# Retention scores of a transformer's mixers: two heads in one group, and a new order of tasks

**Profiler page.** One profiled execution on the slowest core, in us unless ns is written; L12 is line 12 of the kernel. 1 busy time (PEld: TensorE's weight loads), 2 busy tenths in 40 slices (PEclk: granted clock), 3 DMA queues, 4 the chain that ended last, 5 costly groups with the idle time before them and its releaser, 6 DMA issues.

```text
span 1421.4 us, 20354 instructions
## 1 busy us (share of the span) xinstructions
PE 1372.1 (97%) x8145; PEld 1207.7 (85%) x8145; DVE 1014.8 (71%) x1019; ACT 780.8 (55%) x790; POOL 77.8 (5%) x93
## 2 busy tenths in 40 slices
PE   6998999999999999999999999999999999999996
PEld 6987999998988879999989878788888888888874
DVE  5887654567456796555574477888888888888887
ACT  4674444444555444444445544437777767767763
POOL 2000000001000000000000000038000000000000
PEclk9999999999999999999999999999999999999998
DMA  9544666674454456666744443479999999999991
GB/s 272 159 149 121 175 180 190 191 225 130 159 173 139 126 178 190 191 181 179 237 151 138 162 153 106 163 270 323 370 356 362 330 358 359 342 357 374 354 316 58
DMA packets 238851, 317.99 MB, mean 224 GB/s; under 512 B 10544, under 2 KB 141744, under 8 KB 238640
## 3 DMA queue, kind: packets, MB, share of 16 engines
q1 hardware_dynamic: 234048, 300.52, 64.1%
q0 software_dynamic: 4720, 16.32, 4.0%
HBM read 314.70 MB, written 2.10 MB: 223 GB/s over the span
## 4 chain that ended last, share of the span: by engine, by line
PE 82%; DVE 9%; ACT 5%; DMA 1%; issue 1%; POOL 0%; SPq 0%; DVEq 0%; ACTq 0%
PE ps L1808 25%; PE ps L1810 24%; PE ps L1809 24%; DVE w_lo L1080 2%; ACT w_hi L620 1%; PE ps L2208 1%; PE ps L2227 1%; PE ps L2455 1%; DMA lg_all<-in_decay_bwd_dram 1%; DVE w_lo L1662 1%; PE ps L1849 1%; PE ps L2394 1%; ACT scr L900 1%; DVE x L1116 1%; DMA raw<-in_w_in_dram 1%
## 5 line engine op out<-in xcount | busy, mean ns | idle before, releaser
L1080 DVE TENSOR_TENSOR w_lo<-raw,w_hi 128x2048 fp32r<-128x2048 f32 x126 | 287.9, 2290 | 177.3 <-ACT w_hi L620 151.3
L620 ACT ACTIVATE w_hi<-raw 128x2048 fp32r<-128x2048 f32 x99 | 188.6, 1908 | 115.4 <-PE ps L1810 112.9
L1808 PE MATMUL ps<-xt_hi,w_hi 128*128 128x256 f32 x848 | 240.2, 283 | 0.0
L1809 PE MATMUL ps<-xt_lo,w_hi 128*128 128x256 f32 x848 | 239.9, 283 | 0.0
L1810 PE MATMUL ps<-xt_hi,w_lo 128*128 128x256 f32 x848 | 239.9, 283 | 0.0
L1662 DVE TENSOR_TENSOR w_lo<-raw,w_hi 128x2048 fp32r<-128x2048 f32 (+1 forms) x65 | 143.6, 2216 | 29.0 <-ACT w_hi L984 28.9
L1808 PEld LDWEIGHTS ps<-xt_hi,w_hi 128*128 128x128 f32 x848 | 162.6, 192 | 1.5 <-issue 0.7
L1809 PEld LDWEIGHTS ps<-xt_lo,w_hi 128*128 128x128 f32 x848 | 162.7, 192 | 0.9
L1810 PEld LDWEIGHTS ps<-xt_hi,w_lo 128*128 128x128 f32 x848 | 162.7, 192 | 0.0
L1808 PE MATMUL ps<-w_hi,xt_hi 128*128 128x512 f32 (+2 forms) x448 | 160.6, 359 | 1.6 <-DVE scr L1454 1.5
L1810 PE MATMUL ps<-w_hi,xt_lo 128*128 128x512 f32 (+2 forms) x448 | 156.6, 350 | 0.0
(11 more groups left out here) (440 smaller groups left out, 2644.0 us busy)
## 6 DMA issues: line engine op xcount, KB each, us to landing
raw<-in_moe_w_dram SPq DMA_DIRECT2D x144, 512.0 KB, 5.7
raw<-in_w_in_dram SPq DMA_DIRECT2D x99, 512.0 KB, 4.8
scr<-in_moe_w_dram SPq DMA_DIRECT2D x90, 512.0 KB, 7.2
raw<-in_ffn_w_dram SPq DMA_DIRECT2D x66, 512.0 KB, 4.8
scr<-in_moe_w_dram SPq DMA_DIRECT2D x54, 384.0 KB, 5.3
raw<-in_w_gate_dram SPq DMA_DIRECT2D x22, 512.0 KB, 4.0
raw<-in_w_up_dram SPq DMA_DIRECT2D x22, 512.0 KB, 5.3
raw<-in_w_down_dram SPq DMA_DIRECT2D x22, 512.0 KB, 4.4
```

Source lines behind the costliest of these rows:

```text
L620: A_(w_hi[:, slot, :], raw[:, slot, :], ACT.Copy).then_inc(hi_ready, 1)
L1080: TTo(w_lo[:, slot, :], raw[:, slot, :], w_hi[:, slot, :].bitcast(F32), ALU.subtract).then_inc(lo_ready, 1)
L1808: MM(dst, a_hi, b_hi, start=start, stop=False)
L1809: MM(dst, a_hi, b_lo, start=False, stop=False)
```

**Timings so far.**

| what | value |
|---|---|
| time, median of 3 runs | 1423.04 us (1421.91 to 1423.48) |
| span of the profiled execution | 1421.4 us |
| TensorE matmul busy | 1372.1 us (97%) |
| VectorE busy | 1014.8 us (71%) |
| ScalarE busy | 780.8 us (55%) |
| first mixer, from its first retention scores to the attention product | 433.07 to 486.18 us |
| split of a unit, ScalarE (L620) / VectorE (L1080), each | 1.91 / 2.29 us |
| decay of a pair of heads: table load, exponentials (ScalarE), mask (VectorE) | 1.28, 1.70, 1.23 us |
| decay weights of one head (VectorE, four steps) | 1.06 us |
| gate eviction, each of two banks (VectorE, L1454) | 0.69 us |
| centring of four heads (L1517 to L1519) | 2.6 us |
| normalising and gating of four heads (L1176 to L1534) | 3.4 us |
| variance of four heads (L1523, L1524) | 1.4 us |

**Task.**

```python
def hybrid_mixer(h, w_in, b_gate, sink_logits, decay_fwd, decay_bwd, w_o_attn, w_o_ret, w_out):
    q_a, k_a, v_a, q_r, k_r, v_r, g_f, g_b, gate_logits = split_columns(h @ w_in, IN_SIZES)
    y_attn = windowed_gqa(q_a, k_a, v_a, sink_logits) @ w_o_attn
    y_ret = bidirectional_retention(q_r, k_r, v_r, g_f, g_b, decay_fwd, decay_bwd) @ w_o_ret
    gates = jax.nn.sigmoid(gate_logits + b_gate)
    merged = gates[..., :D_MODEL] * y_attn + gates[..., D_MODEL:] * y_ret
    return merged @ w_out

def retention_one_direction(q, k, v, log_gamma, include_diag):
...
    qk = jnp.einsum('bnqhd,bnkhd->bnhqk', qc, kc) * intra_decay
    intra = jnp.einsum('bnhqk,bnkhe->bnqhe', qk, vc)
...
    return (intra + cross).reshape(B, S, H, dv)
...
    n_f = head_group_norm(y_f).reshape(B, S, RET_V_WIDTH).astype(g_f.dtype)
    n_b = head_group_norm(y_b).reshape(B, S, RET_V_WIDTH).astype(g_b.dtype)
    return jax.nn.silu(g_f) * n_f + jax.nn.silu(g_b) * n_b
```

**Patch.** A score step now takes two heads: their four matmuls alternate between the two heads' row groups and result banks, and the pair is announced once. VectorE's weights of one head become a step of their own (`ret_w`). The second half of the list is rewritten: the weights and the products of two heads stand next to each other, decay 1 stands ahead of unit 12, the last products stand after unit 16, and the centring of the second four heads, the transposes of the first four and the second variance stand ahead of unit 18. The step tables get the new name (not shown).

```diff
-          ("decay", 0), ("unit", 12), ("ret_s", 0), ("decay", 1), ("ret_s", 1), ("unit", 13), ("ret_pv", 0), ("ret_s", 2),
-          ("decay", 2), ("unit", 14), ("ret_pv", 1), ("ret_s", 3), ("unit", 15), ("ret_pv", 2), ("ret_s", 4),
-          ("sigmoid", 0), ("ret_pv", 3), ("ret_mean", 0), ("unit", 16), ("ret_var", 0), ("ret_s", 5), ("ret_pv", 4),
-          ("unit", 17), ("ret_norm", 0), ("ret_s", 6), ("ret_pv", 5), ("ret_s", 7), ("unit", 18), ("ret_pv", 6),
-          ("sigmoid", 1), ("ret_pv", 7), ("ret_mean", 1), ("ret_t", 0), ("ret_var", 1), ("ret_norm", 1)]
+          ("decay", 0), ("decay", 1), ("unit", 12), ("ret_s", 0), ("ret_w", 0), ("ret_w", 1), ("decay", 2),
+          ("unit", 13), ("ret_pv", 0), ("ret_pv", 1), ("ret_s", 1), ("ret_w", 2), ("ret_w", 3),
+          ("unit", 14), ("ret_pv", 2), ("ret_pv", 3), ("ret_s", 2), ("ret_mean", 0), ("ret_w", 4), ("ret_w", 5),
+          ("unit", 15), ("sigmoid", 0), ("ret_pv", 4), ("ret_pv", 5), ("ret_s", 3), ("ret_var", 0), ("ret_w", 6), ("ret_w", 7),
+          ("unit", 16), ("ret_pv", 6), ("ret_pv", 7), ("ret_norm", 0), ("ret_mean", 1), ("unit", 17), ("ret_t", 0), ("ret_var", 1),
+          ("unit", 18), ("ret_norm", 1), ("sigmoid", 1)]
...
-                def ret_s(h):
+                def ret_w(h):
 
                     n = 8 * l + h
-                    dve.wait_ge(ev("r_scores"), n + 1)
+                    dve.wait_ge(ev("r_scores"), 4 * l + h // 2 + 1)
...
-                def ret_s(h):
-
-                    n = 8 * l + h
+                def ret_s(pair):
+
                     for q in (5, 6):
                         wait_evacuated(pe, Q + q)
-                    if h < 2:
+                    if pair == 0:
                         pe.wait_ge(ev("attn_mt"), 2 * l + 2)
                     else:
-                        pe.wait_ge(ev("r_weights"), n - 1)
-                    r = slice(h % 4 * 32, h % 4 * 32 + 32)
+                        pe.wait_ge(ev("r_weights"), 8 * l + 2 * pair)
                     for k in range(2):
-                        last = MM(ps[:, 2 + h % 2, k * T:(k + 1) * T], krT[r, h // 4, k * P:(k + 1) * P], qrT[r, h // 4, :], start=True, stop=True)
+                        for h in (2 * pair, 2 * pair + 1):
+                            r = slice(h % 4 * 32, h % 4 * 32 + 32)
+                            last = MM(ps[:, 2 + h % 2, k * T:(k + 1) * T], krT[r, h // 4, k * P:(k + 1) * P], qrT[r, h // 4, :], start=True, stop=True)
                     last.then_inc(ev("r_scores"), 1)
```

More of the change, by code:

```diff
@@ L956, in mixer @@
                 tasks = {"unit": unit, "decay": decays, "gqa_s": gqa_s, "gqa_t": gqa_t,
-                         "gqa_pv": lambda g: g or split_next(U + 8), "gqa_rows": nothing, "gqa_out": gqa_out, "ret_s": nothing, "ret_pv": nothing,
+                         "gqa_pv": lambda g: g or split_next(U + 8), "gqa_rows": nothing, "gqa_out": gqa_out, "ret_s": nothing, "ret_w": nothing, "ret_pv": nothing,
                          "sigmoid": sigmoid, "ret_mean": ret_mean, "ret_norm": nothing, "ret_t": ret_t,
@@ L1588, in mixer @@
                 tasks = {"unit": unit, "decay": decays, "gqa_s": gqa_s, "gqa_t": nothing,
-                         "gqa_pv": nothing, "gqa_rows": gqa_rows, "gqa_out": gqa_out, "ret_s": ret_s, "ret_pv": nothing,
+                         "gqa_pv": nothing, "gqa_rows": gqa_rows, "gqa_out": gqa_out, "ret_s": nothing, "ret_w": ret_w, "ret_pv": nothing,
                          "sigmoid": nothing, "ret_mean": ret_mean, "ret_var": ret_var, "ret_norm": ret_norm, "ret_t": ret_t,
@@ L2350, in mixer @@
                 tasks = {"unit": unit, "decay": nothing, "gqa_s": gqa_s, "gqa_t": gqa_t, "gqa_pv": gqa_pv,
-                         "gqa_rows": nothing, "gqa_out": gqa_out, "ret_s": ret_s, "ret_pv": ret_pv, "sigmoid": nothing,
+                         "gqa_rows": nothing, "gqa_out": gqa_out, "ret_s": ret_s, "ret_w": nothing, "ret_pv": ret_pv, "sigmoid": nothing,
                          "ret_mean": nothing, "ret_var": nothing, "ret_norm": nothing, "ret_t": ret_t,
```

**Outcome.** New time over old: 1.0074, so slower.

| kernel | median of its runs | ratio to the kernel before |
|---|---|---|
| before | 1422.99 us (1421.91 to 1423.48, 4 runs) | |
| changed | 1434.32 us (1431.69 to 1434.81, 4 runs) | 1.0074, 95% interval 1.0062 to 1.0087 |

The change makes the kernel 11.3 us slower, or 0.8%. The span of the profiled execution is 1432.8 us against 1421.4.

A forecast was written before the change was run, and what follows sets the result against it. TensorE was taken as the bound: 3.3 us saved and 1.7 us idle a mixer, the attention product 3.3 us late, less a vanished 1.3 us wait, net +2.0 a mixer, +4 for two: 1427 us, range 1421.5 to 1432.

The forecast's parts named there:

- The saved groups: Scores in each mixer: seven score groups become four, saving TensorE 3 x about 1.1 = 3.3 us.
- Decay 1 ahead of unit 12: On ScalarE and VectorE: exponentials of 1.70 us delay the gate eviction that releases unit 13, +1.7 us of idle TensorE.
- The late gate eviction: At the mixer's end: unit 18's gates evicted at 489.4 us, so the attention product starts 3.3 us late.
- the old 1.3 us wait: TensorE's wait ahead of the far half of the retention output product: vanishes, since the last rows are ready earlier.
- Net +2.0 us a mixer, +4 us for two: Sum over both mixers: attention product 3.3 us late, less the vanished 1.3 us wait ahead of the far half.
- The strongest way to the other side: Evictions slip in earlier, the attention product's wait nearly goes, saved groups remain: about 1419 us; faster by over 0.2%: 0.13.

**Why the prediction was wrong.**

The forecast was 1427 us (1421.5 to 1432), 4 us slower; it came out 11.3 us slower, at 1434.3.

**Main cause.** The new order leaves TensorE idle 2.42 us ahead of unit 13 and 4.81 us ahead of the attention product in each mixer, where 0.75 and nothing stood. That costs twice: about 3.9 us as lateness, and about 7.0 us because TensorE's granted clock falls to 0.50 (1.2 GHz) behind three of these four waits (all but the first mixer's 2.42 us) and the real matmuls there run at half speed. With the idle time filled by matmuls of a constant, all real work in its place, the clock stayed at 1.00 in both mixers of the profiled execution and the kernel took 1427.8 us.

Of the two placements in the list, decay 1's decides. With decay 1 alone put back behind unit 12 the kernel took 1426.5 us, with unit 18 alone put back ahead of the second centring 1434.2, and with both 1427.2: the second edit only exchanges the 4.81 us wait for one of 3.60 us ahead of the far half of the retention output product, with its own fall of the clock.

**The saved groups: right.** Forecast were 3.3 us a mixer from seven score groups becoming four, since two heads on different row groups overlap already. With both placements put back the stretch from the first scores to the attention product was 3.05 us shorter than before. Issued head by head, a group of two heads still took 1.14 us and the kernel the same 1434.3 us, so the alternation adds nothing. The Trainium skill, page "TensorE: Matmul & The Clock Gate", section "Part 3: Packing small matmuls — row/col tiling", says that matmuls on different row groups run at the same time; the trace agrees, with 1.13 us for eight instructions of two heads and 1.13 us for four of one.

**Decay 1 ahead of unit 12: right in size.** ScalarE's exponentials now stand ahead of the split and the eviction that release unit 13. Forecast was a wait of 0.75 + 1.7 = 2.45 us; 2.42 was measured.

**The late gate eviction: right in size.** Centring, squaring and splits now stand ahead of the eviction of unit 18's gates, whose banks the attention product writes. The forecast had TensorE wait 4.9 us (484.6 to 489.5) and start the attention product 3.3 us late. It waited 4.81 us and was 3.04 us late, and the old 1.3 us wait ahead of the far half shrank to 0.18.

**The step that failed: "Net +2.0 us a mixer, +4 us for two".** As the cost of waiting it is right. From the first scores to the transposes of the merged rows the two mixers together take 152.50 us in the changed kernel with its idle time filled, where the clock is at 1.00. Before the change they take 148.6 if the first mixer, whose clock is at 1.00, is counted twice (2 x 74.29). That is +3.9, as forecast. The sum lacked a term: it took TensorE's speed for constant across the waits, and the lower clock behind them cost 7.04 us for two mixers. Without the filling the same stretches go from 150.15 us before to 159.54 after. That is +3.9 of lateness, +7.0 of clock, and -1.6 for a loss of clock that the old profile itself had in its second mixer: +9.4 in all. The remaining 1.95 us of the spans' difference lie ahead of the first scores, in unchanged code. There the changed kernel's profile has the clock at 0.63 and 0.69 in the two 5 us stretches from 115 us on, the old one's at 0.71 and 1.00; and the first scores stood anywhere between 432.4 and 438.1 us in the profiles of the six variants.

The Trainium skill, same page, section "Part 1: The HAM clock gate (the "warmup" mystery)", says that an idle array runs at 1.2 GHz and that sustained work brings 2.4 back. By that rule the forecast's own wait of 4.9 us would have carried a term for slow matmuls behind it. The trace agrees: 0.50 from 490 to 494 us behind the 4.81 us wait, and 1.00 from 496 on.

**The strongest way to the other side: it didn't come about.** It had VectorE and ScalarE slip the evictions in earlier than chained, and the time near 1419 us. They did not: TensorE waited 4.81 us where 4.9 was chained. No order that was tried was faster than the kernel before: with unit 18 put back alone the kernel took 1434.2 us, with decay 1 put back as well 1427.2, and with the remaining wait filled 1423.4, the time of the kernel before. In the last two the 3.05 us that TensorE saves end in a wait of 3.60 us (in the last, mostly filled) for the last retention rows, which come 69.26 us behind the first scores (68.74 before the change). TensorE's release of the chain that makes these rows came only 1.1 us earlier than before, and inside the chain VectorE waited 1.53 us for a ScalarE split that stood behind the second gates' sigmoid, which the new list puts last. The forecast had no term for this move of the sigmoid. It costs nothing in the changed kernel, where the far half waited 0.18 us; it shows once the 4.81 us wait is gone. Whether the four groups would pay with the sigmoid back in its old place wasn't tried.

**What to carry to other kernels.**

- Where an engine's own waits are short, look for the chain that stands behind the one wait left. It may be the bound of the whole stage, and time saved on the busiest engine (97% here) comes back as a wait: with both placements put back TensorE reached the attention product 3.05 us earlier and then waited 3.60 us ahead of the far half, where it had waited 1.3.
- Price idle time of TensorE twice, as lateness and as slow matmuls behind it. Here 7.2 us of idle time a mixer cost about 2 us of lateness, thanks to the saved groups, and 3.5 us of clock. A wait that can't be avoided can be filled with matmuls on a free bank: that left the real work where it was (56.16 us against 56.15 from the scores to the attention product) and gave back 6.6 us.
- In a list that all engines follow in order, a step moved for TensorE's sake also moves what ScalarE and VectorE do ahead of TensorE's release. Follow that release (the eviction) first, and then every engine of the chain: the sigmoid moved to the end of the list put a ScalarE split 1.53 us behind where VectorE wanted it.

**What the runs showed of the hardware.**

- The fall behind a wait of 2.4 us comes and goes with the same code: not in the first mixer of the changed kernel's profile and in the second; in both mixers with the score groups issued head by head, and in both with unit 18 alone put back. Behind waits of 3.6 and 4.8 us it came in all ten mixers that were profiled with such a wait unfilled. So one short wait has two prices: with decay 1 put back, the second mixer gained 2.8 us more than the first.
- The kernel before has a fall of its own without any wait in front of it. Its clock is 0.84 and 0.82 in the 10 us from 845 on in the second mixer, in the midst of retention products and scores and with TensorE busy throughout, while its only listed wait from 822.5 to 860 us is the 0.7 us at the start of unit 13:

```profile
845.00:850.00 5.00, 5.00 (x30) 0.84 0.16 62
850.00:855.00 5.00, 5.00 (x20) 0.82 0.67 210
```

  It didn't recur in that place in the changed kernel or its variants. What causes it wasn't tried and stays open; so idle time is what brought the clock down in the new order, and not the only thing that can.
- Two heads' scores overlap though the second head's matmuls are issued behind all of the first's. In the kernel before this is seen once a mixer, and with head-by-head groups in every one (1.14 us for eight instructions).
